# Two value projections of an fp32 encoder layer: eight plain jobs, and the same as seven block products

## The chip, the cores and the metric

One core of a Trainium2 chip runs the whole program. The metric is the device time of one launch in microseconds (us). The kernel is written with one program for each engine: PE (TensorE, matmuls and transposes), DVE (VectorE), ACT (ScalarE), POOL (GpSimd, here a few tensor products and the DMAs that add into memory), SP (SyncE, only DMAs). An engine runs its program strictly in the order in which it is written, and waits on semaphores by name.

## What is computed

Two layers (DEPTH 2) work on x of 512 positions by 1024 channels, all in fp32. In each layer h is the RMS norm of x, and one projection of h gives twelve parts. Branch A is a gated spatial mix of u and v with a SiLU gate; branch B is attention with four heads of 128, where an indexer picks 128 keys per query; two sigmoid gates merge the branches.

```
topk = min(256, 512 // 4)                              # 128 keys, found 8 at a time: 16 rounds
proj = einsum('bsd,de->bse', rms_norm(x, norm_g), w_in)
(a_u, a_v, a_z, b_q, b_k, b_v, b_z, i_q, i_k, i_w, g_a, g_b) = split_columns(proj)
y_a = spatial_gating(gelu(a_u), gelu(a_v), a_z, ...)    # layer norm of gelu(a_v) inside
q, k = rope(rms_norm(b_q)), rope(rms_norm(b_k))         # per head, with gains
y_b = sparse_attention(q, k, b_v, rope(i_q), rope(i_k), i_w, topk) * silu(b_z)
merged = sigmoid(g_a + bias_a) * (y_a @ w_oa) + sigmoid(g_b + bias_b) * (y_b @ w_ob)
x = x + merged @ w_out
```

a_v (called va here) and b_v (vb) are 512 columns each.

## The kernel before

**Precision.** An fp32 operand is split into a rounded part (hi) and a remainder (lo), and a product takes three passes of matmuls: hi by lo, lo by hi, hi by hi. A weight unit is 512 KB (256 rows by 512 columns). SP loads it into one of four slots of `w_raw`; ACT rounds it (`w_hi`, L1064), then DVE subtracts (`w_lo`, L1426, `remainder`). Four units make one plain block of weights.

**Jobs.** A layer is a list of jobs (`GROUPS`), and every engine walks through them by job number n: iq (the index queries, 0 to 3), k (4 to 7), q (8 to 11), vb, va, u, zb, za (4 each), ga (14, the first gate), oa (8, branch A's projection), gb (14, the second gate), ob (8), out (14). In a plain job of a projection PE runs 24 matmuls of 512 columns (L858 to L860): eight slices of the depth, three passes.

**Seven products.** ga, gb and out are computed in 2 x 2 blocks with seven products instead of eight (`PRODUCTS`: a11, a12, s5, s6, s3, s4, a22; `GATE_PRODUCTS` gives their order in a gate: a11, a12, s5, s3, s6, s4, a22), two jobs each. Each product has two weight units. For s5, s3, s4 and a22 the weights are sums of blocks: no load by SP, but a DMA of POOL's queue that adds a block to what the slot still holds from four units before (`add_weights`, L732), after that unit's remainder is made. Four products also take a sum of blocks of h on the other side ("h sums": s5, s3, s6, s4). ACT copies blocks of h (`H_PARTS`, L1184), POOL's queue adds further blocks by DMA (`add_term`, L711: each waits until the one before it into the same tile has landed), ACT rounds the sum (`h_sum_rounded`, L1171) and DVE makes its remainder (L1566). In the gates a DVE add joins two products (`gate_added`, L1579). Which job rounds which late unit stands in tables (`LATE_GATE_UNITS`, one for ACT and one for DVE).

**Around the v projections.** Each k and q tile is copied by ACT into `stage` (L1219); POOL multiplies it by the row's scale (L694), the gains (L697) and the cosines (L680), DVE by the sines, and adds both (`rotate`, L1435 to L1439); PE transposes the result two jobs after the tile's own job, and ACT copies that to `k_t` or `q_t` (`rotated_copied`, L1263). The index scores are 24 steps, two in each of the jobs 6 to 17: PE multiplies (L802, L803), ACT applies the ReLU into `probs` (L1276), DVE sums (`index_add`, L1482, L1484). The top-k rounds run on DVE: a round is MAX8 (L1495) and MATCH_REPLACE8 (L1496) with a load between them; three blocks of queries need 16 each, on 256, 384 and 512 scores. `TOPK_SLOTS` gives for each job the rounds of each block. The attention itself runs in every second job of ga, oa and gb: DVE's row maximum (L1513), ACT's exponential (L1300) and scaling (L1306), PE's transposes, ACT's copy.

On ACT the work of a job stands in this order: rounding of the weights that are due, the evacuation of the job's bank, a rotated tile's copy, and what else the tables give it (`beside`).

## Time and profile before

| | |
|---|---|
| median of the runs (lowest, highest) | 781.27 us (781.23, 783.35) |
| the profiled execution, its span | 781.41 us, 779.6 us |
| PE busy, share of the span | 769.0 us, 99% |
| DVE busy | 626.6 us, 80% |
| ACT busy | 426.5 us, 55% |
| POOL busy | 169.5 us, 22% |
| the two v projections, first layer | 89.20 to 140.40 us |
| first gate | 209.60 to 256.05 us |
| branch A's projection oa | 256.05 to 284.10 us |

A layer takes some 382 us, and the second repeats the first. The busy shares say which engine could set the time, the windows by stage say where another comes near it, and the timelines which instruction waits for which. Numbers in [brackets] in the prediction name the groups of rows below.

### The profile page before, as it was taken

To read this page: it belongs to the slowest core of one execution; us is meant where nothing else is said; L and a number is where in the kernel's file an instruction comes from. 1 tells how busy PE (TensorE), PEld (TensorE's weight loads), DVE (VectorE), ACT (ScalarE), POOL (GpSimd) and SP (SyncE) were. 2 spreads that over 40 slices of the span, in tenths; PEclk is the share of its full clock that TensorE was granted. 3 is DMA by queue.
4 is the path that set the end of the run, shared out by engine and by line. 5 is a ranking of instruction groups with operands and counts; after the bars stand their busy time and mean duration, and the time that the engine had idled before them with its cause. 6 is when DMAs were issued, how large, how long until landed. Compare 5 with 4: busy or idle time off the path is not lost.

```text
span 779.6 us, 12200 instructions
## 1 busy us (share of the span) xinstructions
PE 769.0 (99%) x4412; PEld 675.4 (87%) x4412; DVE 626.6 (80%) x1050; ACT 426.5 (55%) x790; POOL 169.5 (22%) x151
## 2 busy tenths in 40 slices
PE   7999999999999999999999999999999999999998
PEld 7988888888899889988899888888889998999886
DVE  5779999988768675779986798999887768746895
ACT  6566646342577447735564775643435773566342
POOL 1257511100130103012211674021012101110130
PEclk9999999999999999999999999999999999999999
DMA  9634237742796339685873522469148954577684
GB/s 333 227 113 130 82 108 146 168 119 82 148 154 190 81 78 147 201 234 111 191 240 102 170 82 82 135 139 213 55 88 171 175 163 63 111 142 225 164 148 123
DMA packets 54542, 113.67 MB, mean 146 GB/s; under 512 B 3537, under 2 KB 8849, under 8 KB 54481
## 3 DMA queue, kind: packets, MB, share of 16 engines
q0 software_dynamic: 22960, 47.27, 32.8%
q1 hardware_dynamic: 31232, 65.02, 25.9%
q8 instruction: 35, 0.57, 0.3%
q10 hardware_dynamic: 288, 0.59, 0.2%
q14 instruction: 27, 0.21, 0.1%
HBM read 97.14 MB, written 6.29 MB: 133 GB/s over the span
## 4 chain that ended last, share of the span: by engine, by line
PE 80%; DVE 7%; DMA 5%; ACT 4%; issue 3%; POOL 0%; SPq 0%; ACTq 0%; DVEq 0%; POOLq 0%
PE bank L858 15%; PE bank L860 15%; PE bank L859 15%; PE bank L926 5%; PE bank L928 5%; PE bank L927 5%; PE bank L979 5%; PE bank L832 2%; PE bank L850 2%; PE bank L895 2%; PE bank L896 2%; PE bank L897 2%; DVE w_lo L1426 2%; PE bank L788 1%; DMA g_a<-h_raw 1%
## 5 line engine op out<-in xcount | busy, mean ns | idle before, releaser
L1426 DVE TENSOR_TENSOR w_lo<-w_raw,w_hi 128x1024 fp32r<-128x1024 f32 x156 | 201.5, 1302 | 14.5 <-ACT w_hi L1064 8.8
L1064 ACT ACTIVATE w_hi<-w_raw 128x1024 fp32r<-128x1024 f32 x156 | 160.1, 1052 | 21.8 <-DMA w_raw<-in_w_out 15.1
L858 PE MATMUL bank<-w_lo,h_hi 128*128 128x512 f32 x256 | 100.5, 393 | 0.0
L860 PE MATMUL bank<-w_hi,h_hi 128*128 128x512 f32 x256 | 100.0, 390 | 0.0
L859 PE MATMUL bank<-w_hi,h_lo 128*128 128x512 f32 x256 | 99.9, 390 | 0.0
L732 POOL DMA_DIRECT2D w_raw<-in_w_in x32 | 38.6, 1207 | 237.8 <-DVE w_lo L1426 237.8
L926 PE MATMUL bank<-h_hi,w_lo 128*128 128x256 f32 x256 | 75.7, 296 | 0.0
L858 PE MATMUL bank<-h_lo,w_hi 128*128 128x512 f32 x192 | 75.3, 392 | 0.0
L860 PE MATMUL bank<-h_hi,w_hi 128*128 128x512 f32 x192 | 74.8, 390 | 0.0
L859 PE MATMUL bank<-h_hi,w_lo 128*128 128x512 f32 x192 | 74.8, 389 | 0.0
L928 PE MATMUL bank<-h_hi,w_hi 128*128 128x256 f32 x256 | 72.5, 283 | 0.0
L927 PE MATMUL bank<-h_lo,w_hi 128*128 128x256 f32 x256 | 72.5, 283 | 0.0
L926 PE MATMUL bank<-hs,w_lo 128*128 128x256 f32 x192 | 56.4, 294 | 1.9 <-DVE w_lo L1426 1.9
L860 PEld LDWEIGHTS bank<-w_hi,h_hi 128*128 128x128 f32 x256 | 48.1, 188 | 10.2
L1495 DVE MAX8 top<-score 128x8 f32<-128x256 f32 (+2 forms) x96 | 53.5, 557 | 3.6 <-DVE g_a L1628 1.9
L859 PEld LDWEIGHTS bank<-w_hi,h_lo 128*128 128x128 f32 x256 | 48.1, 188 | 9.3
L858 PEld LDWEIGHTS bank<-w_lo,h_hi 128*128 128x128 f32 x256 | 48.1, 188 | 9.3
L928 PE MATMUL bank<-hs,w_hi 128*128 128x256 f32 x192 | 53.9, 281 | 0.0
L927 PE MATMUL bank<-hs,w_hi 128*128 128x256 f32 x192 | 53.8, 280 | 0.0
L1496 DVE MATCH_REPLACE8 score<-top,score 128x256 f32<-128x256 f32 (+2 forms) x96 | 52.1, 542 | 0.0
L926 PEld LDWEIGHTS bank<-h_hi,w_lo 128*128 128x128 f32 x256 | 49.1, 192 | 1.6 <-issue 1.4
L927 PEld LDWEIGHTS bank<-h_lo,w_hi 128*128 128x128 f32 x256 | 49.1, 192 | 1.6 <-issue 1.4
(208 smaller groups left out, 1856.0 us busy)
## 6 DMA issues: line engine op xcount, KB each, us to landing
w_raw<-in_w_in SPq DMA_DIRECT2D x88, 512.0 KB, 4.3
w_raw<-in_w_in POOLq DMA_DIRECT2D x32, 512.0 KB, 6.0
w_raw<-in_w_out POOLq DMA_DIRECT2D x16, 512.0 KB, 6.4
w_raw<-in_w_out SPq DMA_DIRECT2D x12, 512.0 KB, 4.1
out<-x_sb POOLq DMA_DIRECT2D x4, 1024.0 KB, 5.5
w_raw<-in_w_oa SPq DMA_DIRECT2D x8, 512.0 KB, 3.3
w_raw<-in_w_ob SPq DMA_DIRECT2D x8, 512.0 KB, 4.2
x_sb<-out POOLq DMA_DIRECT2D x2, 2048.0 KB, 10.2
```

The costliest lines, as they stand in the source:

```text
L732: pool.dma_start(w_raw[:, slot], block_weights(layer, u), accum_op=ALU.add) \
L858: nc.tensor.matmul(dst, s_h, m_l, start=(n == 0), stop=False)
L859: nc.tensor.matmul(dst, s_l, m_h, start=False, stop=False)
L860: last = nc.tensor.matmul(dst, s_h, m_h, start=False, stop=(n == len(pairs) - 1))
L926: nc.tensor.matmul(dst, w_lo[:, wk, col], a_hi[:, k], start=first and i == 0, stop=False, skip_group_check=True)
L927: nc.tensor.matmul(dst, w_hi[:, wk, col], a_lo[:, k], start=False, stop=False, skip_group_check=True)
L928: last = nc.tensor.matmul(dst, w_hi[:, wk, col], a_hi[:, k], start=False, stop=(k == HALF_K - 1), skip_group_check=True)
L979: last = nc.tensor.matmul(dst[:, 0:width], h[:, k, tok], w[:, k, first:first + width], start=(k == 0 and n == 0), stop=(k == KD - 1 and n ...
L1064: nc.scalar.activation(hi, w_raw[:, raw_slot(layer, u)], ACT.Copy).then_inc(s_whi.sem, 1)
L1426: nc.vector.tensor_tensor(lo, w_raw[:, raw_slot(layer, u)], hi.bitcast(F32), ALU.subtract) \
L1495: vec.link(dve, nc.vector.max(top8[:], s))
L1496: vec.link(dve, nc.vector.match_replace(s, top8[:], s, TAKEN))
```

## The change

vb and va become one group v of 14 jobs (12 to 25) in the seven-product form, with vb as the left and va as the right half of the columns, 12 matmuls of 512 columns in each job. u then begins at job 26, and the layer has 96 jobs. What goes with it:

- v takes 14 weight units instead of 8, eight of them made by POOL's adds. They, like ga's and gb's, stand in POOL's program behind all rope tiles. The banks of a11, s5, s3 and a22 are copied by ACT (`v_out`), those of a12, s6 and s4 added by DVE (`v_added`).
- The h sums are needed earlier: the copies move to the last index job and the k jobs, the terms (`next_term`) to places between POOL's rope tiles, the rounding and the remainders from ga to the first five v jobs. SP stores the rounded s5 and s4 operands in DRAM (`hold`) and loads them again for ga.
- The gains of q and k are multiplied into the cosine and sine tables once a layer (`gains_in_tables`, four POOL operations), the scale of a k row goes into ACT's copy (`k_staged`, four pieces at the end of the job), that of a q row into the exponential. POOL keeps one operation for each tile.
- Top-k rounds leave the v jobs: of 16 rounds on 256 scores five are in jobs 10 and 11 and eleven in u; the rounds on 384 follow in u, zb, za and four jobs of ga; those on 512 in ga (five), and oa (eleven, seven before).
- The places of blocks in the weight buffers, the banks and the fill value of masked scores are chosen anew.

```diff
-    ("vb", "w_in", COL["vb"], 4), ("va", "w_in", COL["va"], 4), ("u", "w_in", COL["u"], 4),
+    ("v", "w_in", COL["vb"], 14), ("u", "w_in", COL["u"], 4),
...
-H_PARTS_AFTER = {JOB_VB[2]: 0, JOB_VB[3]: 1, JOB_VA[0]: 2, JOB_VA[1]: 3, JOB_VA[3]: 4, JOB_ZA[1]: 5}
+H_PARTS_AFTER = {JOB_IQ[3]: [0, 1], JOB_K[0]: [2, 3], JOB_K[2]: [4], JOB_K[3]: [5]}
...
-H_HI_AFTER = {JOB_ZA[3]: "s5", JOB_GA[0]: "s3", JOB_GA[2]: "s6", JOB_GA[4]: "s4"}
-H_LO_AFTER = {JOB_GA[1]: "s5", JOB_GA[3]: "s3", JOB_GA[5]: "s6", JOB_GA[7]: "s4"}
+H_HI_AFTER = {JOB_V[0]: "s5", JOB_V[1]: "s3", JOB_V[2]: "s6", JOB_V[3]: "s4"}
+H_LO_AFTER = {JOB_V[1]: "s5", JOB_V[2]: "s3", JOB_V[3]: "s6", JOB_V[4]: "s4"}
...
-TOPK_SLOTS = {10: [(1, 1)], 11: [(1, 1)], 12: [(1, 2)], 13: [(1, 2)], 14: [(1, 2)], 15: [(1, 3)], 16: [(1, 3)],
-              17: [(1, 2)], 18: [(2, 3)], 19: [(2, 3)], 20: [(2, 3)], 21: [(2, 3)], 22: [(2, 3)],
-              23: [(2, 1), (3, 1)], 24: [(3, 2)], 25: [(3, 2)], 26: [(3, 1)], 31: [(3, 1)], 39: [(3, 1)],
-              45: [(3, 1)], 46: [(3, 1)], 47: [(3, 2)], 49: [(3, 1)], 51: [(3, 2)], 53: [(3, 1)]}
+TOPK_SLOTS = {10: [(1, 2)], 11: [(1, 3)], 26: [(1, 4)], 27: [(1, 4)], 28: [(1, 3)], 29: [(2, 3)], 30: [(2, 2)], 31: [(2, 2)],
+              32: [(2, 2)], 33: [(2, 2)], 37: [(2, 1)], **{n: [(2, 1)] for n in range(39, 47, 2)}, 46: [(3, 1)], 47: [(3, 1)],
+              49: [(3, 1)], 50: [(3, 1)], 51: [(3, 1)], 52: [(3, 2)], 53: [(3, 2)], 54: [(3, 1)], 55: [(3, 2)], 56: [(3, 1)],
+              57: [(3, 2)], 59: [(3, 1)]}
...
+                    if u in (UNIT_FIRST[V_G] + 8, UNIT_FIRST[V_G + 1]):
+                        i = int(u == UNIT_FIRST[V_G + 1])
+                        sp.wait_ge(s_hslo.sem, s_hslo.at(layer, H_ROUNDED.index(("s5", "s4")[i]) + 1))
+                        for j, part in enumerate(v_operand(("s5", "s4")[i])):
+                            sp.dma_start(hold[2 * i + j], part.bitcast(F32)).then_inc(s_hold[i].sem, 16)
...
+                def times_cos_gains(n, m):
+                    pool.wait_ge(s_rot.sem, s_rot.at(layer, n))
+                    nc.gpsimd.tensor_tensor(
+                        rope_a[:, 0:HEADS * DH].rearrange("p (h d) -> p h d", h=HEADS),
+                        stage[:, n % 2, 0:HEADS * DH].rearrange("p (h d) -> p h d", h=HEADS),
+                        rope_g[:, m // TILES, m % TILES, 0].unsqueeze(1).to_broadcast([P, HEADS, DH]),
+                        ALU.mult).then_inc(s_cos.sem, 1)
...
+                    if i == 6:
+                        pool.wait_ge(s_hterm["s3"].sem, s_hterm["s3"].at(layer, 32))
+                        add_term("s6", 1, h_sum_raw("s3"))
+                    if i == 7:
+                        part_copied("a22 hi to s4")
+                        add_term("s4", 0, h_sum_raw("s3"))
+                        add_term("s4", 1, bottom(h_lo, slice(HALF_K, KD)).bitcast(F32))
...
                 for n in range(2 * TILES):
-                    g_bc = kg_bc if n < TILES else qg_bc
-                    tile = stage[:, (TILES + n) % 2, 0:HEADS * DH].rearrange("p (h d) -> p h d", h=HEADS)
-                    pool.wait_ge(s_rinv.sem, s_rinv.at(layer, n + 1))
-                    poo.link(pool, nc.gpsimd.tensor_tensor(
-                        tile, tile, rstd[:, HEADS * n:HEADS * n + HEADS].unsqueeze(2).to_broadcast([P, HEADS, DH]),
-                        ALU.mult))
-                    nc.gpsimd.tensor_tensor(tile, tile, g_bc[:].unsqueeze(1).to_broadcast([P, HEADS, DH]),
-                                            ALU.mult).then_inc(s_xg.sem, 1)
-                    pool.wait_ge(s_xg.sem, s_xg.at(layer, n + 1))
-                    times_cos(TILES + n, stage[:, (TILES + n) % 2, 0:HEADS * DH], HEADS, DH, cq[:, n % TILES])
+                    next_term(n)
+                    pool.wait_ge(s_stage.sem, s_stage.at(layer, TILES + n + 1))
+                    times_cos_gains(TILES + n, n)
...
-                for g in (GA_G, GB_G):
+                for g in (V_G, GA_G, GB_G):
                     for u in range(UNIT_FIRST[g], UNIT_FIRST[g] + SEVEN):
                         if unit_adds(u):
                             add_weights(u)
-                        if u == UNIT_FIRST[GA_G] + 5:
-                            part_copied("a22 hi to s4")
-                            add_term("s4", 0, h_sum_raw("s3"))
-                            add_term("s4", 1, bottom(h_lo, slice(HALF_K, KD)).bitcast(F32))
...
+                for k in range(HALF_K):
+                    if p == 0 and k % 2 == 0:
+                        pe.wait_ge(s_wlo.sem, s_wlo.at(layer, UNIT_FIRST[V_G] + 2 * PRODUCTS.index(name) + k // 2 + 1))
+                    wk, first = w_k.start + k, k == 0 and name in OPENS
+                    nc.tensor.matmul(dst[:], a_hi[:, k, tok], w_lo[:, wk], start=first, stop=False, skip_group_check=True)
+                    nc.tensor.matmul(dst[:], a_lo[:, k, tok], w_hi[:, wk], start=False, stop=False, skip_group_check=True)
+                    last = nc.tensor.matmul(dst[:], a_hi[:, k, tok], w_hi[:, wk], start=False, stop=(k == HALF_K - 1),
...
-                if name == "s5":
-                    act.wait_ge(s_job.sem, s_job.at(layer, JOB_ZA[-1] + 1))
-                    act.wait_ge(s_hterm["s3"].sem, s_hterm["s3"].at(layer, 32))
...
+            def k_staged(layer, n):
+                t = n - JOB_K[0]
+                src, free = bank[bank_of(n)], s_free[bank_of(n)]
+                act.wait_ge(s_rinv.sem, s_rinv.at(layer, t + 1))
+                for h in range(HEADS):
+                    cols = slice(h * DH, (h + 1) * DH)
+                    act_.mark(nc.scalar.activation(stage[:, (TILES + t) % 2, cols], src[:, cols], ACT.Copy,
+                                                   scale=rstd[:, HEADS * t + h:HEADS * t + h + 1]))
...
+                if name in ("a12", "s6", "s4"):
+                    b = bank_of(n)
+                    part = dict(a12=v_b[:, p], s6=v_a[:, p], s4=v_a[:, 2 + p])[name]
+                    dve.wait_ge(s_job.sem, s_job.at(layer, n + 1))
+                    dve.wait_ge(s_vsnap.sem, s_vsnap.at(layer, dict(a12=0, s6=4, s4=2)[name] + p + 1))
+                    vec.link(dve, nc.vector.tensor_tensor(part, part, bank[b][:], ALU.add))
```

POOL's program around the last rope tiles (q2 and q3) and the first weight adds, which are the first gate's. Before:

```order
L680 TENSOR_TENSOR rope_a<-stage,rope 128x512 [waits tile_rotated,heads_scaled]
L694 TENSOR_TENSOR stage<-stage,rstd 128x512 [waits heads_rstd]
L697 TENSOR_TENSOR stage<-stage,qg_bc 128x512 [waits gpsimd_steps]
L680 TENSOR_TENSOR rope_a<-stage,rope 128x512 [waits tile_rotated,heads_scaled]
L711 DMA h_raw<-h_beside 128x1024 [waits h_part_copied]
L711 DMA h_raw<-h_lo 128x4x256 [waits h_part_copied]
L711 DMA h_raw<-h_hi 128x4x256 [waits h_term_added_s5]
L711 DMA h_raw<-h_beside 128x1024 [waits h_part_copied]
L711 DMA h_raw<-h_lo 128x4x256 [waits h_term_added_s5]
L711 DMA h_raw<-h_raw 128x1024 [waits h_term_added_s3,h_term_added_s5]
L711 DMA h_raw<-h_raw 128x1024 [waits h_term_added_s6,h_term_added_s3]
L732 DMA w_raw<-in_w_in 128x2x512 [waits weights_lo] x2
```

The same place now, from the term ahead of q2's tile; the adds begin with v's, and the 24 are those of v, ga and gb:

```order
L754 TENSOR_TENSOR rope_a<-stage,rope_g 128x512 [waits tile_rotated,tile_staged]
L764 DMA h_raw<-h_raw 128x1024 [waits h_term_added_s6,h_term_added_s3]
L754 TENSOR_TENSOR rope_a<-stage,rope_g 128x512 [waits tile_rotated,tile_staged]
L764 DMA v_a<-h_raw 128x1024 [waits h_part_copied]
L764 DMA v_a<-h_lo 128x4x256 [waits h_term_added_s4]
L754 TENSOR_TENSOR rope_a<-stage,rope_g 128x512 [waits tile_rotated,tile_staged]
L818 DMA w_raw<-in_w_in 128x2x512 [waits weights_lo] x24
```

Each tile has one operation; ahead of q3's stand the two terms of the s4 sum (into the tile `v_a`), and the weight adds follow directly.

ACT's program before, from q3's job 11 into vb's first job 12 (copy of q3's stage, then q1's and q2's transposed tiles), where `weights_raw` is a load by SP:

```order
L1092 ACTIVATE std<-ms,eps 128x4 [waits scalar_steps]
L1219 ACTIVATE stage<-bank 128x512
L1263 ACTIVATE q_t<-bank 128x4x128 [waits scalar_steps,rotated_transposed]
L1276 ACTIVATE probs<-bank 128x384 [waits scalar_steps,index_added,index_logits]
L1276 ACTIVATE probs<-bank 128x384 [waits index_added,index_logits]
L1064 ACTIVATE w_hi<-w_raw 128x1024 [waits job_done,weights_raw0]
L1227 ACTIVATE v_b<-bank 128x512 [waits x_stashed_tiles_23,job_done]
L1263 ACTIVATE q_t<-bank 128x4x128 [waits scalar_steps,rotated_transposed]
L1276 ACTIVATE probs<-bank 128x384 [waits scalar_steps,index_added,index_logits]
L1276 ACTIVATE probs<-bank 128x384 [waits index_added,index_logits]
L1064 ACTIVATE w_hi<-w_raw 128x1024 [waits job_done,weights_raw1]
```

And now, to the same copies of job 12, where `weights_added` is an add by POOL's queue:

```order
L1220 ACTIVATE std<-ms,eps 128x4 [waits scalar_steps]
L1360 ACTIVATE stage<-bank 128x512
L1410 ACTIVATE q_t<-bank 128x4x128 [waits scalar_steps,rotated_transposed]
L1423 ACTIVATE probs<-bank 128x384 [waits scalar_steps,index_added,index_logits]
L1423 ACTIVATE probs<-bank 128x384 [waits index_added,index_logits]
L1179 ACTIVATE w_hi<-w_raw 128x1024 [waits job_done,weights_added0]
L1179 ACTIVATE w_hi<-w_raw 128x1024 [waits job_done,weights_added1]
L1272 ACTIVATE v_b<-bank 128x512 [waits tile_rotated,job_done]
L1410 ACTIVATE q_t<-bank 128x4x128 [waits rotated_transposed]
L1423 ACTIVATE probs<-bank 128x384 [waits scalar_steps,index_added,index_logits]
L1423 ACTIVATE probs<-bank 128x384 [waits index_added,index_logits]
```

Job 12 had one rounding of a loaded unit ahead of its copies, and now has two of added units there.

DVE's program in the first jobs of oa, where L1495 and L1496 are a top-k round on 512 scores and L1513 is the row maximum of the attention. Before:

```order
L1495 MAX top<-score 128x8
L1496 MATCH_REPLACE score<-top,score 128x512 [waits vector_steps]
L1628 SCALAR_TENSOR_TENSOR g_a<-g_a,bank 128x512 [waits gate_a_half,job_done,vector_steps]
L1513 ISA probs,row_max<-bank,score 128x384 [waits vector_steps,probs_transposed,scores]
L1513 ISA row_max 128x1
L1516 TENSOR_SCALAR neg_max<-row_max 128x1 [waits vector_steps]
L1503 RECIPROCAL row_inv<-row_sum 128x1 [waits exponentials]
L1495 MAX top<-score 128x8
L1496 MATCH_REPLACE score<-top,score 128x512 [waits vector_steps]
L1426 TENSOR_TENSOR w_lo<-w_raw,w_hi 128x1024 [waits weights_hi,vector_steps]
L1628 SCALAR_TENSOR_TENSOR g_a<-g_a,bank 128x512 [waits gate_a_half,job_done]
L1495 MAX top<-score 128x8 [waits vector_steps]
```

Now, from the same place (L1649 and L1650 are the round, L1667 the maximum):

```order
L1649 MAX top<-score 128x8
L1650 MATCH_REPLACE score<-top,score 128x512 [waits vector_steps]
L1649 MAX top<-score 128x8 [waits vector_steps]
L1650 MATCH_REPLACE score<-top,score 128x512 [waits vector_steps]
L1798 SCALAR_TENSOR_TENSOR g_a<-g_a,bank 128x512 [waits gate_a_half,job_done,vector_steps]
L1667 ISA probs,row_max<-bank,score 128x384 [waits vector_steps,probs_transposed,scores]
L1667 ISA row_max 128x1
L1671 TENSOR_SCALAR neg_max<-row_max,rstd 128x1 [waits heads_rstd,vector_steps]
L1657 RECIPROCAL row_inv<-row_sum 128x1 [waits exponentials]
L1649 MAX top<-score 128x8
L1650 MATCH_REPLACE score<-top,score 128x512 [waits vector_steps]
L1649 MAX top<-score 128x8 [waits vector_steps]
```

Between two row maxima there are more rounds than before.

## Rows read from the trace of the kernel before

**Rows 1.** The page's busy time by engine, with the share of the span.

```profile
PE 769.0 (99%) x4412; PEld 675.4 (87%) x4412; DVE 626.6 (80%) x1050; ACT 426.5 (55%) x790; POOL 169.5 (22%) x151
```

**Rows 2.** Windows by stage: length, busy time and count per engine, clock, DMA, GB/s.

```profile
core 0: us, PE busy (x) PEld busy (x) DVE busy (x) ACT busy (x) POOL busy (x), PEclk, DMA share, GB/s
89.20:140.40 51.20, 51.20 (x237) 42.78 (x236) 47.75 (x98) 28.68 (x49) 12.01 (x9) 1.00 0.48 117
140.40:162.20 21.80, 21.80 (x98) 18.05 (x97) 20.73 (x45) 7.48 (x9) 3.91 (x4) 1.00 0.84 188
...
209.60:256.05 46.45, 45.51 (x377) 45.10 (x376) 33.85 (x62) 36.00 (x68) 8.53 (x7) 1.00 0.81 172
256.05:284.10 28.05, 28.05 (x137) 23.02 (x136) 21.68 (x46) 10.86 (x20) 2.41 (x2) 1.00 0.33 65
...
471.10:522.30 51.20, 51.20 (x238) 42.79 (x237) 47.76 (x98) 28.68 (x49) 11.95 (x9) 1.00 0.48 117
778.40:779.60 1.20, 0.00 (x0) 0.00 (x0) 0.00 (x0) 0.00 (x0) 0.00 (x0) 0.53 0.25 94
```

**Rows 3.** Timeline of PE in v: start, duration in us, instruction.

```profile
97.00 0.40 PE L858 MATMUL bank<-w_lo,h_hi 128*128 128x512 f32 x1
...
110.01 0.39 PE L858 MATMUL bank<-w_lo,h_hi 128*128 128x512 f32 x1
...
115.45 0.39 PE L802 MATMUL bank<-ki_lo,qi_t 128*128 128x512 f32 x1
```

**Rows 4.** Waits: engine, for what, us in total, times, longest.

```profile
PEld bank L926 <- DVE w_lo L1426: 2.3, 2, 1.1
```

**Rows 5.** Groups by line, the h sums' rounding: busy us, mean ns, idle before.

```profile
L1171 ACT ACTIVATE hs<-h_raw 128x1024 fp32r<-128x1024 f32 x4 | 4.2, 1044 | 0.0
```

**Rows 6.** Timeline of DVE in the first k job; brackets: idle before and releaser.

```profile
55.07 1.41 DVE L1469 TENSOR_TENSOR qi_t<-bank,qi_t 64x512 fp32r<-64x512 f32 x2 [0.86 <-ACTq L1265]
```

**Rows 7.** Timeline of POOL, cosine products of the last q tiles.

```profile
91.57 1.29 POOL L680 TENSOR_TENSOR rope_a<-stage,rope 128x512 f32<-128x512 f32 x1
...
98.33 2.15 POOL L680 TENSOR_TENSOR rope_a<-stage,rope 128x512 f32<-128x512 f32 x1
```

**Rows 8.** Timeline of ACT around the first v job: stages of q2, q3, a copy.

```profile
84.25 0.58 ACT L1219 ACTIVATE stage<-bank 128x512 f32<-128x512 f32 x1
...
90.88 0.58 ACT L1219 ACTIVATE stage<-bank 128x512 f32<-128x512 f32 x1
...
96.77 0.60 ACT L1263 ACTIVATE q_t<-bank 128x512 f32<-128x512 f32 x1
```

**Rows 9.** Timeline of POOL, DMAs that add; the duration is their issue.

```profile
158.35 0.86 POOL L711 DMA_DIRECT2D h_raw<-h_raw  x1 [4.38 <-DMA h_raw<-h_raw]
193.38 1.21 POOL L732 DMA_DIRECT2D w_raw<-in_w_in  x1 [34.17 <-DVE w_lo L1426]
...
211.01 1.28 POOL L711 DMA_DIRECT2D g_a<-h_lo  x1 [8.48 <-DMA g_a<-h_raw]
```

**Rows 10.** DMA issues: count, KB each, median us from issue to landing.

```profile
w_raw<-in_w_in POOLq DMA_DIRECT2D x32, 512.0 KB, 6.0
...
h_raw<-h_raw POOLq DMA_DIRECT2D x4, 512.0 KB, 4.9
```

**Rows 11.** Timeline of DVE in v: weight remainders, an index sum.

```profile
97.13 2.20 DVE L1426 TENSOR_TENSOR w_lo<-w_raw,w_hi 128x1024 fp32r<-128x1024 f32 x1
...
105.48 1.22 DVE L1426 TENSOR_TENSOR w_lo<-w_raw,w_hi 128x1024 fp32r<-128x1024 f32 x1
...
114.98 0.75 DVE L1484 SCALAR_TENSOR_TENSOR score<-probs,head_w,score 128x512 f32<-128x512 f32 x1
```

**Rows 12.** Groups by line, the top-k rounds on 512 scores.

```profile
L1495 DVE MAX8 top<-score 128x8 f32<-128x512 f32 x32 | 22.1, 689 | 2.2 <-DVE g_a L1628 1.9
L1496 DVE MATCH_REPLACE8 score<-top,score 128x512 f32<-128x512 f32 x32 | 21.6, 676 | 0.0
```

**Rows 13.** Timeline of DVE in oa: a merge product and a row maximum.

```profile
259.06 0.69 DVE L1628 SCALAR_TENSOR_TENSOR g_a<-g_a,bank 128x512 f32<-128x512 f32 x1 [1.60 <-issue]
...
270.74 0.56 DVE L1513 CUSTOM_DVE_ANT_0 probs<-bank,score 128x384 f32<-128x384 f32 x1 [0.35 <-DVE g_a L1628]
```

321 lines of the change are left out of this document (220 added, 101 removed).

## The prediction

> **What bounds the kernel now.** I read the page's busy shares first: PE is busy for 99% of the span, DVE for 80%, ACT 55%, POOL 22% [rows 1]. The windows show whether that holds by stage: PE is busy for all 51.20 us of the two v projections, for all 28.05 of the branch projection oa, and for 45.51 of the 46.45 of the first gate; DVE has 3.5 us free in the first, 6.4 in the second, 12.6 in the third [rows 2]. A matmul that goes is therefore worth its full price, and a new wait of PE costs its full length. The layers repeat (the second layer's v stage has the same figures [rows 2]), so layer 0 is worked out and doubled. The sum is made against the profiled execution, 781.41 us with a span of 779.6; the median of the runs is 781.27.
>
> **A, matmuls removed.** Both v projections were 8 jobs of 24 matmuls of 512 columns; now they are 14 of 12, so 24 fewer. 24 consecutive ones start between 110.01 and 115.45 [rows 3]: **-5.44 a layer**.
>
> **B, the first gate's own wait.** In its seventh job PE waits for a weight remainder, at most 1.1 us a layer [rows 4], because ACT is rounding h sums there (1.04 each [rows 5]). The roundings leave for the v jobs: **-1.1**, bounds -1.1 and 0.
>
> **C, the h sums' copies in the index and k jobs.** ACT makes four copies of an h sum's size, about 1.05 as the rounding of that size [rows 5], in the last index job and the first k job, and now scales each k tile in four pieces after DVE's reciprocal. The remainder of the index queries on DVE already waits for ACT (0.86 ahead of 55.07 [rows 6]) and comes one or two copies later; PE's first k transposes need it, and of that part sticks out: **+0.7**, bounds 0 and 1.5. POOL does one operation per k and q tile where it did three (the last of three is 1.29 to 2.15 [rows 7]), but it was never last there: nothing gained.
>
> **D, a chain through POOL's queue at the start of v.** POOL works in order. Ahead of the last rope tile (q3) now stand the last two terms of an h sum, the second waiting until the first has landed; behind that tile stand all adds of weight blocks, v's first.
> - q2's stage is copied at 84.83 (84.25 + 0.58 [rows 8]); with POOL's slow tile time of 2.15 [rows 7] its product ends near 86.9, and the first term is issued.
> - How long it takes: such a term was waited for 4.38 us after an issue of 0.86 in one place and 8.48 after one of 1.28 in another, where a weight add was under way [rows 9]; the transfer table has 4.9 [rows 10]. I take 5.3, since no weight add runs here: the second term goes out at 92.2, 1.3 for its issue.
> - q3's product then starts at 93.5, not at 91.46 when its stage is copied [rows 8], and ends near 95.1. The first s5 unit's add is issued there and lands 6.0 later [rows 10], 101.1; the second's issue comes 1.2 later [rows 9], and it lands near 102.5.
> - ACT's job 12 begins with the rounding of these two units, 1.05 each. Queued behind that on ACT are the copies of v's bank and of q2's transposed tile, 0.60 each [rows 8], and the index copies: q2's tile is out at about **105.5**. On DVE, the first unit's remainder stands ahead of q3's rotation in the same way.
> - PE waits for both. Before, it stood after the same 24 matmuls at 97.00 [rows 3]; the index products that follow the transposes would have started at 98.3, and with ACT's two index copies after 105.5 they start at 107.2: **+8.9**.
> Nothing hides it: the a12 product needs no added weights, but stands behind the wait in PE's program. Lower bound, with no wait for the term: product 91.5 to 92.8, adds landing at 98.8 and 100.2, q2's tile at 102.8, so +6. Upper bound: 9.8 for the first term, so +13.5.
> POOL's 2.15 beside a DVE remainder of 2.20 instead of 1.22 [rows 7, 11] shows that the two engines can hold each other up. The Trainium skill, "SBUF — State Buffer", section "🔬 SBUF: two separate sides", goes further: a DMA of POOL's queue can starve of descriptors while DVE runs an operation that takes the port they share. By that rule D would be near its upper end, +13.5. The trace speaks against it: the wait of 4.38 was taken in a stretch where DVE was 95% busy [rows 2, 9].
>
> **E, DVE's backlog in v.** Before PE may start the second half of the seventh v job (s3), DVE owes from there on five weight remainders and four of h sums (1.22 each), two bank adds (0.68), nine index sums (0.75 or less [rows 11]) and four small ones, 19.9 us with gaps of 0.04: 20.9. It starts 0.6 after q2's copy, so it is done 21.5 after it. PE gets there 1.7 + 4.5 x 2.72 + four sets of index products of 0.9 = 17.6 after it: **+3.9**, bounds 2 and 5.5. Before, top-k rounds filled this place, and PE waited for none of them. The clock might fall in a gap of nine us: it reads 0.53, the lower level of 1.2 GHz, once PE has stopped at the end [rows 2]. Slower matmuls would run in the shadow of DVE's backlog here, so nothing is added.
>
> **F, top-k rounds in the first gate and oa.** The gate's rounds go from 2 to 9, oa's from 7 to 11. A round on 512 scores costs 0.69 + 0.68 [rows 12] and 0.09 for the load between: 1.5; four of the gate's are on 384, some 1.2. The gate has 12.6 us of DVE free and loses four remainders of h sums (4.9), but its five long rounds lie in its last six jobs, and I have DVE 2.2 late at its end. Four more rounds in oa are 6.0; the one wait there with room is 1.60 [rows 13]. The row maximum at 270.74 waited 0.35 for DVE's own work, not for PE [rows 13], and ACT and PE follow it at once: no other slack. 2.2 + 6.0 - 1.6 = **+6.6**, in PE waits at the end of the gate, in oa and at the second gate's start; bounds 3 (two rounds fit in the 6.4 that are free) and 8.
>
> Costed at nothing: eight transfers of 512 KB a layer for the stored h sums (DMA is busy 0.48 in v, 0.81 in the gate [rows 2]; the loads are asked for some 10 us ahead, and 6.0 is the longer time for that size [rows 10]); six more weight roundings on an ACT that is 55% busy; POOL's four table products in the index jobs, where it has room. If the loads were late, PE would wait in the gate's fifth job.
>
> Sum per layer: -5.44 - 1.1 + 0.7 + 8.9 + 3.9 + 6.6 = **+13.6**; both layers +27.1: 781.4 + 27.1 = **808.5**.
>
> **The rivals.**
> - *Faster: the adds are in time.* If ACT and DVE find the added units landed, C to F come to nothing: 781.4 - 2 x 6.54 = 768.3. For it: the first gate has the same kind of adds, the first issued at 193.38, 16 us ahead of its stage [rows 9]. Against it: here no add can go out before q3's product, and that not before 91.46. Chance 0.06, with 0.07 more for a time within 0.3% of now (2.3 us, about what a measurement tells from no change), where D is at its lower bound and E and F are nothing.
> - *Slower, only v waits.* The rounds fit into the gate and oa, F is nothing: 781.4 + 2 x 7.0 = 795. For it: 12.6 and 6.4 us are free. It decides by whether DVE is on time at the row maximum of 270.74. Chance 0.20.
> - *Slower, but all terms at their lower bounds*: -6.54 + 0 + 6 + 2 + 3 = +4.5, 790. Chance 0.13.
> - *Slower by more*: D at its upper bound gives 818, C, E and F at theirs as well 825. What exceeds 823 gets 0.04.
>
> **How the numbers follow.** The forecast, from 803 to 823, has 0.50. The range leaves out the faster case, the even one and what lies above 823: 787 to 823. Faster 0.06, same 0.07, slower 0.87.
>
> **What would show it.** Right: a PE gap of 7 to 10 us after v's second job, ended by ACT's copy of q2; ACT idle ahead of a rounding until an added weight has landed; POOL idle between the two terms; a v stage of 58.6 us instead of 51.2; no wait in the gate's seventh job; PE waits behind DVE's row maxima in oa. Wrong: a v stage of 46 us (D and E fall), oa at its old 28 (F falls). The forecast fails above all if POOL's queue is not what comes last at the start of v.

## The result, and the profile after

The changed kernel takes 816.71 us in the median (815.3 to 820.81), 4.6% more than before: ratio 1.0456, interval 1.0421 to 1.0491. The forecast was 808.5 with a range of 787 to 823. Its profiled execution is the longest of its runs: 820.81 us with a span of 818.2, 38.6 more than the 779.6 of before.

The page's busy line of the changed kernel, against [rows 1]:

```profile
span 818.2 us, 12258 instructions
PE 771.0 (94%) x4364; PEld 672.6 (82%) x4364; DVE 623.8 (76%) x1075; ACT 447.9 (55%) x834; POOL 153.1 (19%) x143
```

PE lost 48 matmuls, yet its busy share fell from 99% to 94%: the time went into waits. PE's busy time did not fall with the count, because some matmuls ran at a lower clock. The windows by stage (columns as in [rows 2]): v in both layers, the first gate, oa and the second gate, then three stretches inside v.

```profile
90.50:151.30 60.80, 48.88 (x214) 39.69 (x213) 43.97 (x63) 36.29 (x59) 12.26 (x10) 0.92 0.82 185
490.80:552.40 61.60, 48.33 (x214) 39.33 (x213) 44.66 (x63) 36.50 (x59) 12.22 (x10) 0.92 0.82 186
220.40:267.80 47.40, 45.55 (x376) 45.02 (x375) 38.04 (x77) 32.91 (x65) 7.21 (x6) 1.00 0.80 196
267.80:299.90 32.10, 29.94 (x139) 24.06 (x138) 26.50 (x59) 12.20 (x23) 2.39 (x2) 0.95 0.29 52
299.90:352.10 52.20, 50.60 (x407) 48.38 (x406) 35.56 (x57) 35.03 (x58) 7.44 (x7) 1.00 0.67 152
...
98.90:109.40 10.50, 0.12 (x1) 0.00 (x0) 2.59 (x4) 3.08 (x4) 2.15 (x2) 0.72 0.80 120
109.40:112.40 3.00, 2.92 (x10) 2.85 (x11) 2.23 (x5) 2.79 (x5) 0.00 (x0) 0.50 0.91 156
112.40:115.40 3.00, 3.00 (x12) 2.32 (x12) 2.90 (x5) 2.98 (x5) 1.20 (x1) 0.77 0.07 10
```

Where the 38.6 us went, as the length of each stage from the end of PE's last matmul in one to that in the next, first layer / second layer:

| stage | before | after | difference |
|---|---|---|---|
| iq | 37.27 / 25.61 | 38.66 / 25.58 | +1.39 / 0 |
| k | 24.04 / 24.00 | 24.47 / 24.50 | +0.43 / +0.50 |
| v | 51.18 / 51.18 | 60.72 / 61.55 | +9.54 / +10.37 |
| first gate | 46.49 / 46.50 | 47.38 / 48.64 | +0.89 / +2.14 |
| oa | 28.05 / 28.05 | 32.14 / 32.21 | +4.09 / +4.16 |
| second gate | 50.41 / 50.41 | 52.21 / 52.14 | +1.80 / +1.73 |
| out | 39.44 / 38.08 | 41.05 / 38.08 | +1.61 / 0 |

The other stages are unchanged. Of the 3.0 in iq and out of the first layer most stands in this execution alone, which is also the one 4.1 above its kernel's median: in the profiles of the later kernels iq ends at 39.4 to 40.1 us (41.0 here, 39.6 before), and out takes 39.0 to 40.7.

PE's waits in the table of waits (columns as in [rows 4]):

```profile
PE bank L870 <- ACTq L1412: 21.1, 2, 10.6
PE bank L915 <- DVE z_b L1876: 4.1, 2, 2.0
PE bank L1010 <- DVEq L1757: 3.7, 2, 1.9
PE bank L1039 <- DVE w_lo L1576: 3.3, 2, 1.9
PE bank L924 <- ACT probs L1453: 3.1, 2, 1.6
```

The largest is the one that the chain through POOL was to make, once in each layer. The chain itself, in POOL's timeline of the first layer (columns as in [rows 7, 9]):

```profile
86.96 1.29 POOL L754 TENSOR_TENSOR rope_a<-stage,rope_g 128x512 f32<-128x512 f32 x1 [2.33 <-DVE rot L1590]
88.20 1.04 POOL L764 DMA_DIRECT2D v_a<-h_raw  x1
...
94.81 1.31 POOL L764 DMA_DIRECT2D v_a<-h_lo  x1 [5.57 <-DMA v_a<-h_raw]
95.60 1.85 POOL L754 TENSOR_TENSOR rope_a<-stage,rope_g 128x512 f32<-128x512 f32 x1
96.84 3.01 POOL L818 DMA_DIRECT2D w_raw<-in_w_in  x2
```

then on ACT (columns as in [rows 8]), where the roundings wait for these two adds and the copy of q2's tile (L1410) stands behind them:

```profile
104.21 1.06 ACT L1179 ACTIVATE w_hi<-w_raw 128x1024 fp32r<-128x1024 f32 x1 [9.09 <-DMA w_raw<-in_w_in]
...
107.26 1.06 ACT L1179 ACTIVATE w_hi<-w_raw 128x1024 fp32r<-128x1024 f32 x1 [2.00 <-DMA w_raw<-in_w_in]
...
108.70 0.59 ACT L1410 ACTIVATE q_t<-bank 128x512 f32<-128x512 f32 x1
```

and on PE (columns as in [rows 3]), where the first transpose of q3 waits for it behind the second job and, later, a matmul in the seventh job waits for a remainder:

```profile
98.64 0.39 PE L1041 MATMUL bank<-w_hi,h_hi 128*128 128x512 f32 x1
109.48 0.45 PE L870 MATMUL bank<-eye,rot 128*128 128x128 f32 x1 [10.46 <-ACTq L1412]
...
130.16 0.50 PE L1039 MATMUL bank<-w_lo,hs 128*128 128x512 f32 x1 [1.42 <-DVE w_lo L1576]
```

Read these three from the bottom up: PE stands from 99.0 to 109.5 because ACT does, ACT because two transfers are under way, and these were asked for at 96.84, behind q3's product, which had itself stood behind POOL's 5.57 us between two terms of an h sum.

### The profile page after: what moved, and what is told of

Same layout as the page of the kernel before. It is cut to its first block, busy times and chain, and to the rows that moved or that the text cites. A ratio compares the mean times of both kernels' runs of the same rounds, so it can differ in the third digit from the quotient of the medians.

```text
span 818.2 us, 12258 instructions
## 1 busy us (share of the span) xinstructions
PE 771.0 (94%) x4364; PEld 672.6 (82%) x4364; DVE 623.8 (76%) x1075; ACT 447.9 (55%) x834; POOL 153.1 (19%) x143
## 4 chain that ended last, share of the span: by engine, by line
PE 49%; DVE 24%; issue 10%; DMA 7%; ACT 7%; POOL 1%; DVEq 0%; ACTq 0%; POOLq 0%
PE bank L943 7%; PE bank L942 7%; PE bank L941 7%; DMA w_raw<-in_w_in 6%; PE bank L1092 5%; DVE w_lo L1576 5%; PE bank L1010 4%; PE bank L1012 4%; PE bank L1011 4%; DVE score L1650 4%; DVE top L1649 3%; DVE score L1638 2%; PE bank L978 2%; ACT probs L1447 2%; PE bank L980 2%
## 5 line engine op out<-in xcount | busy, mean ns | idle before, releaser
L1576 DVE TENSOR_TENSOR w_lo<-w_raw,w_hi 128x1024 fp32r<-128x1024 f32 x168 | 203.3, 1219 | 56.0 <-ACT w_hi L1179 52.0
L1179 ACT ACTIVATE w_hi<-w_raw 128x1024 fp32r<-128x1024 f32 x168 | 172.9, 1052 | 56.3 <-DMA w_raw<-in_w_in 31.7
L818 POOL DMA_DIRECT2D w_raw<-in_w_in x48 | 58.8, 1267 | 405.3 <-DVE w_lo L1576 405.3
L1447 ACT ACTIVATE probs<-probs,neg_max,rstd 128x128 f32<-128x128 f32 (+3 forms) x32 | 20.9, 654 | 80.1 <-DVE neg_max L1671 80.1
L1649 DVE MAX8 top<-score 128x8 f32<-128x256 f32 (+2 forms) x96 | 53.5, 557 | 5.2 <-DVE g_a L1798 1.9
L1650 DVE MATCH_REPLACE8 score<-top,score 128x256 f32<-128x256 f32 (+2 forms) x96 | 52.1, 542 | 0.0
L941 PE MATMUL bank<-w_lo,h_hi 128*128 128x512 f32 x128 | 50.5, 394 | 0.0
L943 PE MATMUL bank<-w_hi,h_hi 128*128 128x512 f32 x128 | 50.0, 391 | 0.0
L942 PE MATMUL bank<-w_hi,h_lo 128*128 128x512 f32 x128 | 49.9, 390 | 0.0
L1012 PEld LDWEIGHTS bank<-h_hi,w_hi 128*128 128x128 f32 x256 | 49.0, 191 | 0.0
L943 PEld LDWEIGHTS bank<-h_hi,w_hi 128*128 128x128 f32 x192 | 36.0, 188 | 7.4
## 6 DMA issues: line engine op xcount, KB each, us to landing
x_sb<-out POOLq DMA_DIRECT2D x2, 2048.0 KB, 10.6
```

The costliest lines, as they stand in the source:

```text
L818: pool.dma_start(w_raw[:, slot], block_weights(layer, u), accum_op=ALU.add) \
L941: nc.tensor.matmul(dst, s_h, m_l, start=(n == 0), stop=False)
L942: nc.tensor.matmul(dst, s_l, m_h, start=False, stop=False)
L943: last = nc.tensor.matmul(dst, s_h, m_h, start=False, stop=(n == len(pairs) - 1))
L1012: last = nc.tensor.matmul(dst, w_hi[:, wk, col], a_hi[:, k], start=False, stop=(k == HALF_K - 1), skip_group_check=True)
L1179: nc.scalar.activation(hi, w_raw[:, raw_slot(layer, u)], ACT.Copy).then_inc(s_whi.sem, 1)
```

## The experiments

The first four undo one part of the change each. They share their runs of before (781.28 us).

**1. The adds ahead of the chain.** The first two weight adds of v are issued ahead of q2's tile, and the second term of the s4 sum goes behind q3's.

```diff
                         add_term("s4", 0, h_sum_raw("s3"))
+                    if i == 8:
                         add_term("s4", 1, bottom(h_lo, slice(HALF_K, KD)).bitcast(F32))
...
+                EARLY = (UNIT_FIRST[V_G] + 4, UNIT_FIRST[V_G] + 5)
                 for n in range(2 * TILES):
                     next_term(n)
+                    if n == 6:
+                        for u in EARLY:
+                            add_weights(u)
                     pool.wait_ge(s_stage.sem, s_stage.at(layer, TILES + n + 1))
...
+                next_term(8)
```

> The changed kernel with POOL's queue put in another order: the adds of v's first two s5 units ahead of q2's tile, and the second s4 term behind q3's tile. Theory (POOL's queue holds up ACT's job 12, and DVE's backlog is the next limit): the PE wait of 10.5 us after v's second job goes to under 1, and PE meets the backlog 5 to 7 us long in the seventh v job, where it waits 1.6 to 2.1 now; the v stage is 54 to 55 instead of 61, the time 802 to 805. Rival A (the wait is ACT's and DVE's own order, not the adds): the wait stays, 815 to 817. Rival B (no backlog of DVE, the waits in the seventh job were an after-effect of the gap): the v stage is 48, the time 789 to 792.

Measured: 800.0 us (796.72 to 801.05), ratio 1.0228 (1.0203 to 1.0252). v falls to 52.42 and 50.85. POOL now issues the adds at 83.06, ACT rounds the first at 93.73 without a wait and the second at 96.53, and PE waits 1.13 us. The rows are of POOL, of ACT, and of PE:

```profile
83.06 2.76 POOL L811 DMA_DIRECT2D w_raw<-in_w_in  x2
```

```profile
96.53 1.06 ACT L1185 ACTIVATE w_hi<-w_raw 128x1024 fp32r<-128x1024 f32 x1 [1.74 <-DMA w_raw<-in_w_in]
```

```profile
98.88 0.66 PE L876 MATMUL bank<-eye,rot 128*128 128x128 f32 x4 [1.13 <-DVE rot L1596]
...
119.44 0.64 PE L1045 MATMUL bank<-w_lo,hs 128*128 128x512 f32 x1 [2.12 <-DVE w_lo L1582]
```

So the place of the adds and of the second term in POOL's queue is the cause of the long wait. The wait in the seventh job grows to 2.3, with 0.9 in the sixth (1.6 and 1.8 in the second layer), where 5 to 7 were expected: DVE's backlog was counted too large, and v and the time came out below the 54 to 55 and the 802 to 805 expected. These waits, those of run 3 and those in the account of the terms below are counted from the start of one matmul to the start of the next, less the usual distance; the bracket in a row has the part in which PE was idle, some 0.2 to 0.4 less.

**2. Terms behind the adds.** Both terms of the s4 sum go behind q3's tile and the first two adds; the adds stay behind the tile.

```diff
-                    if i == 7:
+                    if i == 8:
                         part_copied("a22 hi to s4")
...
+                for u in EARLY:
+                    add_weights(u)
+                next_term(8)
```

> The changed kernel with both s4 terms behind v's first two weight adds, which stay behind q3's tile. Theory (the landing of the adds is the larger part, the term's wait only shifts them): q3's product starts some 2.3 us earlier, the adds land 2 to 4 us earlier, and the PE wait after v's second job falls from 10.5 to 7 or 8; the time is 808 to 813, as part of it is lost again to DVE's backlog. Rival (the wait between the two terms is nearly all of it): the PE wait falls under 4, the time to 803 to 806.

Measured: 810.78 us, one run. The wait is 6.4 instead of 10.5, a little under the 7 to 8 expected (both as idle time in PE's rows):

```profile
104.36 1.09 PE L874 MATMUL bank<-eye,rot 128*128 128x128 f32 x4 [6.38 <-ACTq L1416]
```

The terms account for 4 us of the wait. Most of what is left is a transfer that POOL can ask for only behind q3's product: ACT waits 5.5 us for the first added unit and 1.5 for the second.

**3. The rounding later.** The adds stay where they were, and ACT rounds the first added units in v's fourth job, so that nothing of them stands ahead of the copies of q2 and q3.

```diff
-                return [UNIT_FIRST[g] + 4 + i for i, job in enumerate(LATE_GATE_UNITS[engine]) if job == j - FIRST_JOB[g]] + \
+                late = dict(scalar=[3, 3, 3, 3, 3, 4, 6, 7, 8, 8], vector=[3, 3, 3, 3, 4, 5, 7, 7, 8, 9]) if g == V_G else LATE_GATE_UNITS
+                return [UNIT_FIRST[g] + 4 + i for i, job in enumerate(late[engine]) if job == j - FIRST_JOB[g]] + \
```

> The changed kernel with the roundings of v's late units moved in ACT's table from v's first and third job to the fourth (and DVE's remainders with them); POOL's queue is as it was. Theory (ACT holds back q2's copy only because the rounding of an added unit stands ahead of it): PE's wait after v's second job falls from 10.5 to 0 to 2, some 2 to 4 of it come back about the fourth and fifth v job where the units are needed, and DVE's backlog takes more; 803 to 810. Rival (PE needs those units by then in any case): 815 to 817.

Measured: 806.85 us, one run. The first wait is down to 1.06 and 1.87, and 4.6 and 4.9 come back in the fifth job:

```profile
99.07 0.66 PE L871 MATMUL bank<-eye,rot 128*128 128x128 f32 x4 [0.90 <-DVE rot L1591]
...
116.04 0.80 PE L885 MATMUL bank<-ki_lo,qi_t 128*128 128x512 f32 x1 [4.46 <-ACT probs L1424]
```

The copies were late for what stood ahead of them on ACT, as the forecast had it. The units themselves are needed soon after, and the wait moves there.

**4. Top-k rounds left out.** Eleven rounds of a layer are not done, seven in the first gate and four in oa; the rest of the tables is as in the changed kernel.

```diff
+SKIPPED = {39: 1, 41: 1, 43: 1, 46: 1, 47: 1, 49: 1, 50: 1, 52: 1, 54: 1, 55: 1, 56: 1}
...
-                        for _ in range(count):
-                            topk_round(b, done[b])
+                        for i in range(count):
+                            if i >= SKIPPED.get(n, 0):
+                                topk_round(b, done[b])
```

> The changed kernel with 11 top-k rounds of each layer left out: seven in the first gate and four in oa, so that these stages hold as many as before the change (part of the computation is missing). Theory (the added rounds make DVE late there): the PE waits of 2.2 in the gate's twelfth job, 2.2 and 2.3 in oa's fifth and sixth, and 2.2 in the second gate's second job go, 7 to 9 us a layer: 799 to 803. Rival (the row maxima and exponentials are late by their own longer operations, 0.21 and 0.71 instead of 0.15 and 0.62, or by the delay of v): most of the waits stay, over 811.

Measured: 800.58 us (799.94 to 801.21), ratio 1.0245 (1.0228 to 1.0262), 16.1 less than the changed kernel. The gate takes 45.29 in both layers, oa 28.36 and 28.33, the second gate 50.41; v is about as in the changed kernel (59.89 and 61.47). Gate and oa of the first layer:

```profile
217.60:262.90 45.30, 45.30 (x374) 44.94 (x373) 31.37 (x64) 33.74 (x66) 7.21 (x6) 1.00 0.87 213
262.90:291.30 28.40, 28.27 (x141) 23.14 (x140) 21.02 (x45) 11.45 (x22) 2.39 (x2) 1.00 0.34 69
```

PE has no gap left in the gate, and is 1.2 us faster there than before the change: the remainder wait of [rows 4] is gone. A part of the picks is missing from this kernel's output. The eleven rounds cost 7.7 us in the first layer and 9.0 in the second.

**5. The new rounds in the old kernel.** The kernel before, with v as eight plain jobs and only the new places of the rounds (each from job 26 on six jobs earlier).

```diff
-TOPK_SLOTS = {10: [(1, 1)], 11: [(1, 1)], 12: [(1, 2)], 13: [(1, 2)], 14: [(1, 2)], 15: [(1, 3)], 16: [(1, 3)],
...
+TOPK_SLOTS = {10: [(1, 2)], 11: [(1, 3)], 20: [(1, 4)], 21: [(1, 4)], 22: [(1, 3)], 23: [(2, 3)], 24: [(2, 2)], 25: [(2, 2)],
...
```

> The kernel before, with only the table of top-k rounds changed: the same counts of rounds as after the change in jobs 10, 11, u, zb, za, the first gate (9) and oa (11), none in the v jobs. Theory (the rounds alone make DVE late in the gate and in oa): PE waits of some 7 to 9 us a layer come up from the gate's twelfth job on, 795 to 799, and no others. Rival (they come only together with the v stage's backlog and delay): 781 to 785.

Measured: 808.71 us (805.77 to 809.83), ratio 1.0334 (1.0311 to 1.0357): missed, 10 us more than expected. The second gate takes 52.41, oa 30.62 and 31.01, the first gate 52.23 and 50.39, and v, which had lost rounds, is 3.9 us longer. Windows of v and the first gate, then PE's wait in v:

```profile
88.80:143.90 55.10, 52.93 (x238) 43.98 (x237) 34.12 (x54) 28.79 (x49) 12.40 (x9) 0.97 0.45 113
213.10:265.30 52.20, 47.76 (x376) 46.66 (x375) 43.55 (x88) 37.24 (x72) 8.53 (x7) 0.97 0.78 167
```

```profile
104.93 0.86 PE L788 MATMUL bank<-eye,rot 128*128 128x128 f32 x4 [2.17 <-DVE rot L1439]
```

Two readings follow. The same rounds cost the old gate more than the new one (50.4 and 52.2, against 47.4 and 48.6): a likely reason, not isolated, is that it also has the remainders of the h sums, with DVE busy 43.55 us in it and 38.04 in the changed kernel's. And rounds in jobs 10 and 11 are not free: three more there delay DVE's rotation of q3 (L1439), for which PE waits. Run 10 takes that up.

**6. The v stage mended.** As run 1, with the adds ahead of q1's tile, two remainders of h sums two jobs later, and the rounds of jobs 10 and 11 as four and one.

```diff
-H_LO_AFTER = {JOB_V[1]: "s5", JOB_V[2]: "s3", JOB_V[3]: "s6", JOB_V[4]: "s4"}
+H_LO_AFTER = {JOB_V[1]: "s5", JOB_V[2]: "s3", JOB_V[5]: "s6", JOB_V[6]: "s4"}
-TOPK_SLOTS = {10: [(1, 2)], 11: [(1, 3)],
+TOPK_SLOTS = {10: [(1, 4)], 11: [(1, 1)],
...
+                    if n == 5:
+                        for u in EARLY:
+                            add_weights(u)
```

> The changed kernel with POOL's order mended (adds of the first two added units ahead of q1's tile, second s4 term behind q3's) and DVE's work at the start of v eased: two of job 11's three top-k rounds done in job 10, the remainders of the s6 and s4 sums two jobs later (sixth and seventh v job). Theory (DVE's backlog up to the s3 product's second unit sets the rest of the v stage): the waits of 2.3 and 1.1 in the fifth to seventh v job, left with POOL's order alone, shrink by 2.4 (two remainders of 1.22) and more; v stage 47 to 49 us, time 791 to 795. Rival (the units' adds by POOL, not DVE, are late in those jobs): the waits stay, v stage 51 to 52, 798 to 801.

Measured: 792.2 us (790.64 to 796.29), ratio 1.0137 (1.0105 to 1.0169). v takes 48.79 and 48.56, 2.4 and 2.6 less than before the change, without the clock's fall; the rounds still cost in the gates and oa:

```profile
89.20:138.00 48.80, 47.50 (x213) 37.69 (x213) 43.84 (x64) 35.75 (x59) 9.80 (x8) 1.00 0.92 227
207.10:254.60 47.50, 45.65 (x378) 45.16 (x377) 38.23 (x77) 33.22 (x65) 7.18 (x6) 1.00 0.81 195
254.60:286.50 31.90, 29.86 (x138) 24.22 (x137) 26.30 (x59) 11.82 (x22) 2.38 (x2) 0.95 0.29 53
```

**7. The attention later.** As run 6, and the attention's steps from the fifth on one job later, so that DVE has time for the rounds ahead of each row maximum. The rounds' table is fitted to that.

```diff
-_slots = JOB_ZA[2:3] + JOB_GA[::2] + JOB_OA[::2] + JOB_GB[0:11:2]
+_slots = JOB_ZA[2:3] + JOB_GA[0:5:2] + JOB_GA[7::2] + JOB_OA[1::2] + JOB_GB[1:10:2] + JOB_GB[10:11]
```

> As the kernel with the mended v stage, and the attention's steps from the fifth on one job later (the last one excepted, so that it ends in the same job), the top-k rounds spread to match: seven in the first gate, eleven in oa, two in the second gate's first job. Theory (DVE is late at the row maxima by about 7 us a layer, and a job is 3 us): the PE waits in the gate, oa and the second gate fall by 3 to 6 us a layer; 779 to 788. Rival (DVE has too much work in these stages wherever it stands): the waits only move, 789 to 795.

Measured: 796.73 us (796.38 to 798.99), ratio 1.0194 (1.0172 to 1.0215): missed, above the 779 to 788 expected and above the rival's 789 to 795. The first gate is 2.1 and 3.6 faster than in run 6 and oa 3.2 and 2.0, and the second gate 7.8 and 6.0 slower. Windows of oa and the second gate:

```profile
253.10:281.80 28.70, 27.57 (x131) 22.19 (x130) 23.14 (x50) 10.24 (x20) 2.38 (x2) 1.00 0.32 58
281.80:342.00 60.20, 53.23 (x417) 50.15 (x418) 39.68 (x67) 37.90 (x64) 8.50 (x8) 1.00 0.60 139
```

The waits are moved, not removed: what the steps gain in the gate and oa they owe in the second gate, where the attention has to end. That stage also got two rounds here, and the run does not separate the two.

**8, 9, 11, 12. Rounds in other places.** As run 6, with rounds moved out of the gate and oa into v's last jobs, u, zb and za, and into job 9. In these four, two rounds (in run 11 three) on 256 scores stand in job 9 ahead of that job's last two index sums and the causal mask, so a part of the picks is made from unfinished scores. In run 11's trace a round on 256 scores takes 0.43 and 0.41 us in job 9 as in job 10, so the times say what a place costs; none of the four is a version to use.

```diff
-TOPK_SLOTS = {10: [(1, 4)], 11: [(1, 1)], 26: [(1, 4)], 27: [(1, 4)], 28: [(1, 3)], 29: [(2, 3)], 30: [(2, 2)], 31: [(2, 2)],
...
+TOPK_SLOTS = {9: [(1, 2)], 10: [(1, 4)], 20: [(1, 1)], 21: [(1, 1)], 25: [(1, 1)], 26: [(1, 4)], 27: [(1, 3)], 28: [(2, 4)],
+              29: [(2, 3)], 30: [(2, 2)], 31: [(2, 2)], 32: [(2, 2)], 33: [(2, 3)], 37: [(3, 1)], **{n: [(3, 1)] for n in range(39, 53, 2)}, 52: [(3, 1)],
+              53: [(3, 2)], 55: [(3, 2)], 57: [(3, 2)], 59: [(3, 1)]}
```

This is run 12's table; the others differ in a few rounds. Run 8 has them in 20, 21 and 22 of v, nine in oa. Run 9 adds one in v's job 23 and has two early ones on 512 scores in za, seven in oa. Run 11 has three in 9 and four in v's 20, 21, 24 and 25.

> The kernel with the mended v stage, with four top-k rounds more ahead of u: two in q's second job, job 11's one gone, three in v's ninth to eleventh job where DVE has gaps, and one more in za's place; so the first gate holds seven, one in each second job, and oa nine. Theory (the waits in the gate, oa and the second gate are DVE's lateness, 6 to 8 us a layer, and each 512-wide round done before them takes 1.5 off): 4 to 6 us a layer less, 780 to 785. Rival (DVE has no room before either, the rounds come back as waits in v): v stage over 51, time 789 to 795.

> As the one before, with one more round in v's twelfth job and one on 512 scores in za's second job, so that oa holds seven, as before the change. Theory: another 2 us a layer off oa unless v or za begin to wait, 777 to 783. Rival (no room): waits in u, zb or za, where there are none so far, 789 to 795.

> The mended v stage, and the rounds placed by the waits of the two runs before: none in v's eleventh job (it stood ahead of the bank add that PE waited 1.6 for), one each in the thirteenth and fourteenth, three in q's second job, oa down to seven as before the change, the first gate at seven. Theory (every wait left is a piece of DVE work standing ahead of what PE needs): v 48.0 to 48.8, gate 46.6, oa 28.0, second gate 50.4: 776 to 779. Rival (DVE is full, the round taken off oa comes back elsewhere): 782 to 787.

> As the one before with one round less in q's and in v's last jobs, so that oa has eight. Theory: v 48.0 to 48.5, gate 46.6, oa 28.0 to 29.0, second gate 50.4 to 51: 777 to 781. Rival (DVE is full): 782 to 786.

| run | median (us) | ratio, interval | v | first gate | oa | second gate |
|---|---|---|---|---|---|---|
| 8 | 784.41 | 1.0037 (1.0024, 1.005) | 49.44 / 49.43 | 46.61 | 29.53 / 29.67 | 51.07 |
| 9 | 785.97 | 1.0059 (1.0042, 1.0076) | 50.35 / 50.45 | 48.37 | 27.98 | 50.41 |
| 11 | 779.49 | 0.9969 (0.9957, 0.9981) | 48.44 / 48.88 | 47.13 / 47.46 | 27.97 | 50.41 |
| 12 | 782.28 | 1.0006 (0.9998, 1.0015) | 48.53 / 48.50 | 48.07 | 28.33 | 50.75 |

Run 8 lies in its 780 to 785. Run 9 was expected at 777 to 783 and missed: it brought oa back to 28.0, and waits came up of 1.2 in the gate's second job and of 1.4 and 0.7 in v (idle time of PE). Run 12 missed its 777 to 781 and lies in the rival's range (782 to 786: DVE is full); run 11 is just above its 776 to 779. Oa and v in run 11:

```profile
89.90:138.30 48.40, 46.97 (x213) 37.74 (x212) 45.24 (x69) 36.01 (x59) 10.11 (x8) 1.00 0.93 228
254.60:282.60 28.00, 28.00 (x137) 23.04 (x137) 21.66 (x46) 11.96 (x22) 2.38 (x2) 1.00 0.39 76
```

Oa is back at its 28.0 without a gap, v keeps its gain, and the first gate still pays 0.6 to 1.0 over before. Even so the whole is worth 0.3%.

**10. Three rounds in the old kernel.** Only the rounds of jobs 10 and 11 are changed in the kernel before, with three fewer in jobs 16 and 17.

```diff
-TOPK_SLOTS = {10: [(1, 1)], 11: [(1, 1)], 12: [(1, 2)], 13: [(1, 2)], 14: [(1, 2)], 15: [(1, 3)], 16: [(1, 3)],
-              17: [(1, 2)], 18: [(2, 3)], 19: [(2, 3)], 20: [(2, 3)], 21: [(2, 3)], 22: [(2, 3)],
+TOPK_SLOTS = {10: [(1, 2)], 11: [(1, 3)], 12: [(1, 2)], 13: [(1, 2)], 14: [(1, 2)], 15: [(1, 3)], 16: [(1, 2)],
+              18: [(2, 3)], 19: [(2, 3)], 20: [(2, 3)], 21: [(2, 3)], 22: [(2, 3)],
```

> The kernel before, with two top-k rounds more in q's fourth job and one more in its third, taken from the later v jobs; nothing else. Theory (those two rounds stand ahead of q3's rotation on DVE, PE waits for that some 2 us, and its clock falls after the wait): v 3 to 4 us longer in each layer, 787 to 790. Rival (the loss of the v stage in the run with the whole new table came from the v jobs without rounds): 781 to 783.

Measured: 789.08 us, one run. Of the stages v changes most, +3.9 and +2.4 (run 5 had +3.9 and +4.0); the first layer's out is 1.0 longer as well. PE waits 2.2 for q3's rotation in either layer. In the first, the granted clock reads 0.57 in the 4 us that follow; in the second it stays at 1.00 behind the same wait (PE's timeline, then windows, the third of them in the second layer):

```profile
104.77 1.11 PE L788 MATMUL bank<-eye,rot 128*128 128x128 f32 x4 [2.19 <-DVE rot L1439]
```

```profile
104.40:108.40 4.00, 3.63 (x12) 3.38 (x13) 3.68 (x12) 1.53 (x4) 0.00 (x0) 0.57 0.21 81
108.40:112.40 4.00, 4.00 (x19) 3.29 (x18) 3.83 (x10) 1.95 (x3) 0.00 (x0) 1.00 0.43 116
...
491.60:495.60 4.00, 3.99 (x21) 3.48 (x22) 3.68 (x11) 1.89 (x4) 0.00 (x0) 1.00 0.12 45
```

So the 3.9 of run 5 in v comes from these rounds, as a wait and a stretch at the lower clock; where the clock does not fall, only the wait is paid. In the changed kernel the same rounds stood in the shadow of the long wait.

## Why the prediction was right or wrong

**A, the matmuls (-5.44): held.** There are 24 fewer a layer, and run 6's v is 2.4 to 2.6 shorter than before. The other 3 us of the 5.44 do not show even there: PE still stands in short waits, idle for 1.3 us.

**B, the gate's own wait (-1.1): held in the first layer, not in the second.** Run 4's gate is 1.2 shorter than before in both, and the changed kernel's first layer has no wait in the seventh job. In the second layer one of 1.2 is back there, again for a remainder. ACT had waited 1.41 for that unit's added block to land (its rounding begins at 638.61), and the exponential and DVE's remainder came late behind that; in the first layer the add, issued at the same place in the stage, was in time.

**C, the copies (+0.7): +0.43 and +0.50**, inside its bounds; PE's first k transposes wait for DVE's remainder of the index queries, as told.

**D, the chain (+8.9): the mechanism was the one forecast, the size 10.6 and 10.8.** Step by step, from the issue of the first term:

| | forecast | measured |
|---|---|---|
| second term issued | 5.3 | 6.6 |
| weight adds issued | 8.2 | 8.6 |
| first added unit ready for ACT | 14.2 | 16.0 |
| second added unit ready | 15.6 | 19.1 |
| q2's tile copied | 18.6 | 21.1 |

The step that missed is "the second's issue comes 1.2 later, and it lands near 102.5": the first unit was ready 7.4 us after the issue, not 6.0, and the second came 3.05 us behind the first (104.21 and 107.26). In run 2, where the second term does not go out ahead of them, the two were ready 5.9 and 8.5 us after their issue. The 1.3 between the second term's issue and q3's product was too much (0.8 measured), and the adds went out 1.2 us after that product began, not 1.6; that gave part of it back. The Trainium skill ("SBUF — State Buffer", section "🔬 SBUF: two separate sides") has a DMA of POOL's queue starve of descriptors while DVE runs an operation that takes the port they share; by that D would have been +13.5. The rows speak against it here: from 98.90 to 104.20, while the first add was under way, DVE ran nothing, and the transfers were slow nevertheless. From the issue of the adds to the second's landing the DMA engines were busy for 0.97 (0.48 in v before [rows 2]); that this is what slowed them was not tried. The windows of the changed kernel:

```profile
96.84:107.26 10.42, 2.18 (x10) 1.47 (x8) 3.55 (x5) 1.06 (x1) 3.38 (x4) 0.82 0.97 150
98.90:104.20 5.30, 0.12 (x1) 0.00 (x0) 0.00 (x0) 0.00 (x0) 0.95 (x1) 0.94 1.06 158
```

**E, DVE's backlog (+3.9): 3.8 in each layer**, but in two parts. Behind the long wait the third job, from its first transpose to the next job's start, takes 5.91 and 5.41 us where the same instructions took 3.91 before, as its matmuls run at half clock (+2.0 and +1.5). The wait in the seventh job is 1.8 and 2.3. That slow matmuls run in the shadow of the backlog was said. Run 1 shows that the backlog by itself is smaller than 3.9, where PE comes to it without the gap: 3.2 and 3.4 over the sixth and seventh job. The sum of D and E, with A, gives +8.9 and +9.1 of v's +9.5 and +10.4. Of the rest 0.3 and 1.0 stand at the start of the a22 product in the thirteenth job, where PE waits for DVE's bank add; 0.3 a layer is not assigned to a row.

**F, the rounds (+6.6): 7.7 and 9.0, mis-sized as much as D.** "Bounds 3 and 8": the second layer is outside. 1.2 of its 9.0 is the wait named under B, which run 4 does not have either. The forecast let the gate end 2.2 late and took off 1.6 of room in oa. The mechanism is as told: rounds ahead of a row maximum make DVE late there, and what stands behind it waits. A row of ACT in oa:

```profile
286.24 0.71 ACT L1447 ACTIVATE probs<-probs,neg_max,rstd 128x384 f32<-128x384 f32 x1 [6.92 <-DVE neg_max L1671]
```

PE's waits of the first layer are ended by DVE's sum in the gate (L1757), in oa by DVE's product into `z_b`, which stands right behind that row maximum, and in the second gate by ACT's scaled probabilities (L1453). The one in oa:

```profile
286.94 0.91 PE L915 MATMUL bank<-probs_t,v_b 128*128 128x128 f32 x6 [2.03 <-DVE z_b L1876]
```

The places are those of the forecast: the gate's end, oa, and the second gate's start (+1.8 and +1.7), though that stage has no rounds. What was missed is the clock: behind this wait it reads 0.64 for 3 us (0.95 over oa, 1.00 before), so that oa loses 3.8 by the rounds, of which the wait is some 2.2.

**The total.** The forecast had +13.6 a layer; the stages k, v, gates and oa have +16.8 and +18.9, and the medians differ by 35.5, so 17.7 a layer. These stages alone make 35.7, and the forecast had 27.1: D gave 3.6 more (1.7 and 1.9), F 3.5 more (1.1 and 2.4), v's rest beside D and E 1.9, and C and E 0.7 less; the 0.3 left lie in B and in oa, which is 0.3 longer than before even with the rounds out.

**The rivals.** That only v waits (795) is ruled out by run 4: the rounds alone cost 16.1. The faster case, with adds in time, is what run 1 tried, and by itself it is not faster: 800.0. The price of 768.3 for it took the terms E and F as hanging on D, and neither does. What the adds in time are worth is read from run 1, 16.7 us.

**Open.** No version that computes all of the output beat the kernel before; the nearest is run 6 at 792.2. The tables of runs 11 and 12 with the rounds of job 9 behind its sums were not tried. The transfers of the stored h sums were costed at nothing and not isolated; no wait of PE on them appears.

## What to carry to other kernels

A saving of matmuls is paid out only where the engines that fill their operands have room at that place: here 5.4 us a layer were saved on PE, and some 23 came back (5.4 and the net 17.7) from an in-order queue and from work pushed ahead of another stage's deadline. Read what is queued behind a wait before placing an instruction that waits (run 1 gets 16.7 us back by moving three DMAs in POOL's program). And idle time of DVE in a window is no room by itself: of 12.6 us free in the first gate [rows 2] some 7.9 lay between links of a softmax chain (6.5 ahead of reciprocals that wait for ACT's exponentials, 1.4 ahead of row maxima that wait for PE's scores), where a round delays the next row maximum.

## What was not expected of the hardware

A wait of PE can cost more than its length, but need not. After the 10.5 us gap PE's granted clock read 0.50 for 3 us, the lower level of 1.2 GHz, and two neighbouring matmuls of 512 columns start 0.43 apart instead of 0.227 (5.44 over 24, [rows 3]). PE's timeline of the changed kernel:

```profile
111.64 0.63 PE L1039 MATMUL bank<-w_lo,h_hi 128*128 128x512 f32 x1
112.07 0.63 PE L1040 MATMUL bank<-w_hi,h_lo 128*128 128x512 f32 x1
```

After the wait of 2.2 us in run 10 it read 0.57 in the first layer and 1.00 in the second, after that of 2.03 in the changed kernel's oa 0.64; with the wait of 1.85 in its first gate, and of 1.1 in the gate before, the gate's mean stayed at 1.00. The Trainium skill ("TensorE: Matmul & The Clock Gate", section "HAM oscillation — how this bites in real kernels") says that a long wait of PE sends it back to the lower clock, so that the next matmuls start slow; the trace agrees for the gap of 10.5 us, with the 0.50 above. What waits of some 2 us do is told by the rows above alone: behind some the clock fell, behind others not.

The weight remainder on DVE got cheaper without a change of its own: 1219 ns in the mean after, 1302 before, with POOL's instructions down from 151 to 143. The group by line of the changed kernel:

```profile
L1576 DVE TENSOR_TENSOR w_lo<-w_raw,w_hi 128x1024 fp32r<-128x1024 f32 x168 | 203.3, 1219 | 56.0 <-ACT w_hi L1179 52.0
```

A remainder beside a POOL product took 2.20 us where another took 1.22 [rows 7, 11], and the change removes two POOL products for each k and q tile. The two traces bear that out: before, fourteen of these remainders run 0.7 us or more beside a POOL product and take 1.80 to 2.26, and all others at most 1.24; after the change none overlaps one by more than 0.24, and none takes over 1.24. The fourteen make up the difference of the means, 83 ns over 156 remainders, 13 us in all. No run isolates it.
